# Projecting twelve value tiles with the tokens stationary instead of the weights

### What does this kernel compute?

```python
h = rms_norm(x, norm_g[l]) * (1.0 + scale[:, None, :]) + shift[:, None, :]
u = h @ w_in[l]
(m_q, m_k, m_v, m_o, m_z, m_i, m_f,
 f_q, f_k, f_v, f_z, f_f) = jnp.split(u, SPLIT_IDX, axis=-1)
...
ig = (m_i + b_igate[l]).transpose(0, 2, 1)
lf = jax.nn.log_sigmoid(m_f + b_fgate_m[l]).transpose(0, 2, 1)
h_m = jax.nn.sigmoid(m_o) * mlstm(mq, mk, m_v, ig, lf)
y_m = head_layer_norm(h_m, mlstm_norm_g[l]) * jax.nn.silu(m_z)
...
y_f = forgetting_attention(fq, fk, f_v, logf) * jax.nn.silu(f_z)
x = x + gate[:, None, :] * (jnp.concatenate([y_m, y_f], axis=-1) @ w_out[l])
```

### What does the change do?

The twelve value tiles become twelve units: three groups of 512 value features, each by four quarters of the tokens. In a unit 128 tokens of `h` are stationary and 512 value features move, so that the result is already tokens by features; a unit fills one PSUM half, one bank for each 128 tokens. Two units run interleaved, the second two contraction steps behind. The transposes, the copy to `u_copy` and VectorE's copy to the staging buffer go; ScalarE drains each bank to the staging buffer. The weights of a group (8 slices of 128 x 512, high in the room of `u_copy`, low in three other places) are replaced slice by slice once both units of the group's second pair have used a slice. The four mLSTM `z` tiles now come ahead of the values. The gate chain is no longer interleaved with tiles: ScalarE runs all its steps ahead of the first drain, GpSimd all its transfers ahead of the first unit's store.

```diff
+            NORM, GATE, VALUE = 0, 2 * G, 3 * G
+            UNITS = 3 * G
+            CONV, SILU, END = VALUE + UNITS, VALUE + UNITS + 2 * G, VALUE + UNITS + 3 * G
...
@@ sync
+                def load_value(i):
+                    group, k = divmod(i, KT)
+                    column = VALUE_COLUMNS[group]
+                    if i >= 4:
+                        sp.wait_ge(v_split, i - 3)
+                    sp.dma_start(v_land[i % 4], a["w_in"][0, k * P:(k + 1) * P, column:column + NB]).then_inc(ring_landed[i % 4], 16)
@@ gpsimd
-                store_array(TURN)
...
-                store_array(TURN + 1)
-                store_array(TURN + 2)
-                store_array(TURN + 3)
                 pool.wait_ge(step["neg_sum_ready"], 1)
...
                 pool.wait_ge(step["exponentials"], 1)
                 pool.dma_start(scratch["to_turn"], to_turn[:, :, :]).then_inc(gates_stored, 16)
+                for u in range(UNITS):
+                    store_unit(u)
@@ vector
-                def turned(par, n, j):
-                    begin(par, n, j)
-                    dve.wait_ge(post_psum, j - TURN + 1)
-                    dve.wait_ge(stored, (j + 1) * 16)
-                    dve.tensor_copy(stage[:, 0, :], flat(par)).then_inc(finished, 1)
...
+                def split_value(i):
+                    group, k = divmod(i, KT)
+                    dve.wait_ge(ring_landed[i % 4], (PAIRS_OF_TILES // RING + i // 4 + 1) * 16)
+                    if group:
+                        if k < KT - 1:
+                            dve.wait_ge(v_w_free, (group - 1) * (KT - 1) + k + 1)
+                        else:
+                            dve.wait_ge(v_done, group * TT)
+                    dve.tensor_copy(v_hi[:, k, :], v_land[i % 4]).then_inc(v_hi_ready, 1)
+                    dve.wait_ge(v_hi_ready, i + 1)
+                    dve.tensor_sub(v_lo[k], v_land[i % 4], v_hi[:, k, :].bitcast(F32)).then_inc(v_split, 1)
...
                 gate_sums()
-                turned(0, TURN // 2 + 1, TURN + 2)
                 gate_scans()
-                turned(1, TURN // 2 + 1, TURN + 3)
-                turned(0, TURN // 2 + 2, TURN + 4)
                 gate_carries()
-                turned(1, TURN // 2 + 2, TURN + 5)
-                turned(0, TURN // 2 + 3, TURN + 6)
                 gate_exponents()
...
+                for k in range(KT):
+                    split_value(KT + k)
+                    gate_sum_of(k)
+                for k in range(KT):
+                    split_value(2 * KT + k)
@@ tensor
-                        ins = pe.transpose(view[:, t, :], source[:, t * P:(t + 1) * P], ident[:, :])
...
+                def value_step(half, step):
+                    group, part, k = step // (2 * KT), step // KT % 2, step % KT
+                    unit = step // KT * 2 + half
+                    if k == 0:
+                        if unit < 2:
+                            pe.wait_ge(half_free, VALUE + 1 + half)
+                        else:
+                            pe.wait_ge(v_taken, (unit - 1) * HALF_CHUNKS)
+                    if part == 0:
+                        pe.wait_ge(v_split, group * KT + k + 1)
+                    for c in range(HALF_CHUNKS):
+                        first = (unit % 4 * HALF_CHUNKS + c) * P
+                        for h, w in ((h_hi, v_hi[:, k, :]), (h_hi, v_lo[k]), (h_lo, v_hi[:, k, :])):
+                            ins = pe.matmul(ps_u[:, half, c, :], h[:, k, first:first + P], w,
+                                            start=(k == 0 and h is h_hi and w is not v_lo[k]), stop=(k == KT - 1 and h is h_lo))
+                        if k == KT - 1:
+                            ins.then_inc(v_done, 1)
+                    if half == 1 and part == 1 and k < KT - 1:
+                        ins.then_inc(v_w_free, 1)
...
+                STEPS = UNITS // 2 * KT
+                SKEW = 2
+                for step in range(STEPS + SKEW):
+                    if step < STEPS:
+                        value_step(0, step)
+                    if step >= SKEW:
+                        value_step(1, step - SKEW)
@@ scalar
-                for j in range(TURN, TURN + 2 * G):
-                    copy(j % 2, j).then_inc(u_copied, 1)
-                    if j == TURN + 2:
                         act.wait_ge(step["added"], 1)
...
+                def take_unit(u, func):
+                    view = stage[:, 0, :].rearrange("p (j c f) -> p j c f", j=G, f=P)
+                    act.wait_ge(stored, (VALUE + u + 1) * 16)
+                    for c in range(HALF_CHUNKS):
+                        act.wait_ge(v_done, u * HALF_CHUNKS + c + 1)
+                        act.activation(view[:, :, c, :], ps_u[:, u % 2, c, :].rearrange("p (j f) -> p j f", f=P), func
+                                       ).then_inc(v_taken, 1)
+                    act.wait_ge(v_taken, (u + 1) * HALF_CHUNKS)
+                    act.sem_inc(finished, 1)
+                for u in range(2 * G):
+                    take_unit(u, ACT.Copy)
+                act.preload_act_table(ACT.Sigmoid)
+                for u in range(2 * G, 3 * G):
+                    take_unit(u, ACT.Sigmoid)
```

More of the change, by code:

```diff
@@ L187, in modulate_and_project @@
             gain_ready = sem("gain_ready")
-            u_copied = sem("u_copied")
+            v_hi_ready = sem("v_hi_ready")
+            v_split = sem("v_split")
+            v_w_free = sem("v_w_free")
+            v_done = sem("v_done")
+            v_taken = sem("v_taken")
             squared = sem("squared")
@@ L201, in modulate_and_project @@
             cleared = sem("cleared")
[L202 to L206, removed]
+            chain_loaded = sem("chain_loaded")
+            chain_stored = sem("chain_stored")
             gates_stored = sem("gates_stored")
@@ L213, in modulate_and_project @@
             G = M_HEADS
[L216 to L220, removed]
+            NORM, GATE, VALUE = 0, 2 * G, 3 * G
+            UNITS = 3 * G
+            CONV, SILU, END = VALUE + UNITS, VALUE + UNITS + 2 * G, VALUE + UNITS + 3 * G
+            TILES = END - UNITS
+            UNIT = TT // 4
+            HALF_CHUNKS = 4
+            LOADS = ((2, 2 * G - 2, F_Q + 2 * P), (GATE, G, 4 * M_W))
+            LATER_LOADS = ((VALUE, 2 * G, 0), (VALUE + 2 * G, G, F_Q + 3 * F_W))
+            VALUE_COLUMNS = (F_Q + 2 * F_W, 2 * M_W, 3 * M_W)
+            PIECES_OF_V = len(VALUE_COLUMNS) * KT
+            v_land = [w_land[:, i // 2].rearrange("p k n -> p (k n)")[:, i % 2 * NB:(i % 2 + 1) * NB] for i in range(4)]
+            v_hi = keep["v_hi"]
+            v_lo = [keep["v_lo"][:, k, :] for k in range(KT // 2)] + [
+                w[:, 0].rearrange("p k n -> p (k n)")[:, i * NB:(i + 1) * NB] for w in (w_hi, w_lo) for i in range(2)]
+            assert END == U_TILES and G == 4 and NB == G * P and UNIT == HALF_CHUNKS
             PARTS = [slice(0, (TB - 1) * NB), slice((TB - 1) * NB, SEQ)]
             fox["after"] = {"u_psum": u_psum, "half_free": half_free, "stored": stored, "w_split": w_split,
-                            "finished": finished, "gates_stored": gates_stored, "gate_stored": gate_stored,
+                            "finished": finished, "tiles": TILES, "gates_stored": gates_stored, "gate_stored": gate_stored,
                             "sigmoid_ready": sigmoid_ready}
@@ L258, in load_ada, with load_tiles @@
                 def load_ada(k):
[L259 to L274, removed]
+                    sp.dma_start(gate_piece[:, :], a["w_ada"][0, k * P:(k + 1) * P, 2 * D_MODEL:]).then_inc(ada_landed[k % 2], 16)
+                def load_tiles(first, count, column, swapped):
                     with sp.Fori(0, count // 2) as n:
@@ L278, in _ @@
                             sp.wait_ge(w_split, n * 2 + par + first - 1)
-                            load_w(par, (n * 2 + par) * P + column)
+                            load_w(1 - par if swapped else par, (n * 2 + par) * P + column)
+                def load_value(i):
[4 more added lines that the diff above has]
+                    sp.dma_start(v_land[i % 4], a["w_in"][0, k * P:(k + 1) * P, column:column + NB]).then_inc(ring_landed[i % 4], 16)
+                for load in LOADS:
+                    load_tiles(*load, False)
+                sp.wait_ge(w_split, VALUE)
+                for i in range(KT + 4):
+                    load_value(i)
+                sp.wait_ge(means_psum, 2 * G * TB)
+                load_ada(0)
+                for k in range(KT):
+                    load_value(KT + 4 + k)
+                    if k + 1 < KT:
+                        sp.wait_ge(gate_added, k + 1)
+                        load_ada(k + 1)
+                for i in range(2 * KT + 4, PIECES_OF_V):
+                    load_value(i)
+                sp.wait_ge(v_split, PIECES_OF_V)
+                load_w(1, LATER_LOADS[0][2])
+                load_w(0, LATER_LOADS[0][2] + P)
+                first, count, column = LATER_LOADS[0]
```

(191 more changed lines are left out.)

73 lines of the change are left out of this document (29 added, 44 removed).

### What did one profiled run look like?

The page is one execution under the profiler, slowest core; times in us unless marked ns, Lnnn a source line. Parts: engine busy times, 40 slices in busy tenths (PEclk is TensorE's granted clock), DMA queues, the critical chain, the costliest instruction groups (busy, mean ns, idle before and its releaser), DMA issues.

```text
span 1608.3 us, 21872 instructions
## 1 busy us (share of the span) xinstructions
PE 1539.8 (96%) x8105; PEld 1165.4 (72%) x8105; DVE 817.1 (51%) x1823; ACT 525.1 (33%) x774; POOL 173.3 (11%) x237
## 2 busy tenths in 40 slices
PE   2899999999999999999999899999999997999998
PEld 2677877878887888888888665555555555888886
DVE  5845545321222235553221576766767747676774
ACT  4742322100000022221001556565655644122220
POOL 2000000101000000000000312103112000122221
PEclk9999999999999999999999989999999999999999
DMA  9313133314322212112222534124151037666761
GB/s 342 132 31 131 70 126 130 124 44 87 104 82 93 78 67 77 62 68 105 78 78 82 156 113 135 53 56 142 40 173 51 16 82 243 162 198 174 188 191 58
DMA packets 136045, 177.90 MB, mean 111 GB/s; under 512 B 8572, under 2 KB 102920, under 8 KB 129368
## 3 DMA queue, kind: packets, MB, share of 16 engines
q1 hardware_dynamic: 128512, 129.75, 27.7%
q0 software_dynamic: 7472, 47.36, 7.8%
HBM read 116.93 MB, written 60.16 MB: 110 GB/s over the span
## 4 chain that ended last, share of the span: by engine, by line
PE 82%; DVE 7%; ACT 5%; DMA 4%; SPq 2%; issue 1%; DVEq 0%; ACTq 0%
PE a_ps_u L669 42%; PE m_ps_out L1740 11%; PE f_ps_o L1277 7%; PE f_ps_t L1252 7%; PE f_ps_s L1240 7%; PE a_ps_u L699 1%; DMA m_o_in<-scratch_arrays 1%; DMA a_ada_rows<-in_w_ada 1%; SPq L1571 1%; PE a_ps_u L692 1%; DVE u_copy L522 1%; DVE stage L530 1%; ACT work L873 1%; ACT work L875 1%; ACT work L871 1%
## 5 line engine op out<-in xcount | busy, mean ns | idle before, releaser
L669 PE MATMUL a_ps_u<-a_h_hi,w_in_hi 128*128 128x512 f32 x1120 | 443.2, 396 | 0.9 <-DVEq L494 0.9
L669 PE MATMUL a_ps_u<-a_h_lo,w_in_hi 128*128 128x512 f32 x1120 | 441.7, 394 | 0.0
L669 PE MATMUL a_ps_u<-a_h_hi,w_in_lo 128*128 128x512 f32 x1120 | 307.8, 394 | 0.0
L669 PEld LDWEIGHTS a_ps_u<-a_h_hi,w_in_hi 128*128 128x128 f32 x1120 | 210.5, 188 | 48.4 <-issue 3.2
L669 PEld LDWEIGHTS a_ps_u<-a_h_lo,w_in_hi 128*128 128x128 f32 x1120 | 210.5, 188 | 43.6
L669 PEld LDWEIGHTS a_ps_u<-a_h_hi,w_in_lo 128*128 128x128 f32 x1120 | 206.7, 188 | 44.6
L803 ACT ACTIVATE u_copy<-a_ps_u 128x2048 f32<-128x2048 f32 x28 | 52.8, 1886 | 340.6 <-PE a_ps_u L669 340.6
L412 DVE CAST w_in_hi<-w_in_land 128x1024 fp32r<-128x1024 f32 x36 | 24.9, 692 | 225.5 <-PE a_ps_u L669 165.7
L1410 ACT ACTIVATE f_probs_t<-f_ps_t 128x512 f32<-128x512 f32 (+1 forms) x128 | 65.2, 548 | 100.7 <-PE f_ps_t L1252 100.7
L537 DVE COPY stage<-a_ps_u 128x2048 f32<-128x2048 f32 x12 | 27.5, 2292 | 130.2 <-PE a_ps_u L699 130.2
L1740 PE MATMUL m_ps_out<-m_w_hi,w_in_hi 128*128 128x512 f32 x256 | 86.2, 413 | 2.0 <-DVE m_update L1893 2.0
(11 more groups left out here) (277 smaller groups left out, 2365.8 us busy)
## 6 DMA issues: line engine op xcount, KB each, us to landing
scratch_arrays<-stage POOLq DMA_DIRECT2D x27, 1024.0 KB, 4.1
w_in_land<-in_w_in SPq DMA_DIRECT2D x36, 512.0 KB, 5.5
scratch_qkT<-stage POOLq DMA_DIRECT2D x8, 2048.0 KB, 7.6
w_in_land<-scratch_arrays SPq DMA_DIRECT2D x32, 256.0 KB, 4.6
m_x_in<-in_x SPq DMA_DIRECT2D x16, 512.0 KB, 4.4
out<-m_result SPq DMA_DIRECT2D x15, 512.0 KB, 3.0
a_ada_rows<-in_w_ada SPq DMA_DIRECT2D x3, 2048.0 KB, 16.4
u_copy<-in_x SPq DMA_DIRECT2D x4, 1024.0 KB, 6.2
```

The source lines that it names most:

```text
L669: ins = pe.matmul(ps_u[:, par, b, :], w[:, k, :], h[:, k, cols], start=(k == 0 and i < 2 * len(blocks) and h is h_hi), stop=(k == KT - 1 a ...
```

### How long did it take before?

| | before |
|---|---|
| time, median of 3 (lowest to highest) | 1608.11 us (1606.14 to 1610.21) |
| the profiled execution: its time / its span | 1610.02 us / 1608.3 us |
| granted TensorE clock, mean | 0.990 |
| busy: TensorE / its weight loads | 1539.8 us (96%) / 1165.4 us (72%) |
| busy: VectorE / ScalarE / GpSimd | 817.1 us (51%) / 525.1 us (33%) / 173.3 us (11%) |
| chain that ended last: TensorE / VectorE / ScalarE / DMA | 82% / 7% / 5% / 4% |
| projection's matmuls (L669) in that chain | 42% |
| HBM read / written | 116.93 MB / 60.16 MB |

### Did it help?

The edit saved 1.1% of the run time.

| | before | after |
|---|---|---|
| time, median of 4 (lowest to highest) | 1608.16 us (1606.14 to 1610.21) | 1590.66 us (1589.60 to 1592.87) |
| the profiled execution: its time / its span | 1610.02 / 1608.3 us | 1590.28 / 1588.2 us |
| busy: TensorE / its weight loads | 1539.8 / 1165.4 us | 1515.7 / 1152.1 us |
| busy: VectorE / ScalarE | 817.1 / 525.1 us | 792.8 / 533.7 us |
| granted TensorE clock, mean | 0.990 | 0.985 |

The ratio of the times is 0.989, with a 95% interval of 0.9878 to 0.9902: 17.5 us less, or 1.1%, the interval being 15.8 to 19.6 us.

The account below looks back on a forecast made before the run. The prediction took TensorE, running matmul after matmul, to set the time where the change acts. Its terms summed as 1608.1 - 23.4 + 2 + 8 = 1594.7 us, with 1587 to 1602 us in 8 cases of 10.

Parts of the forecast that it names:

- the sixteen transposes of a tile: Value tiles on TensorE: dropping 192 transposes takes 1.95 us off each tile, 12 x 1.95 = 23.4 us off the path.
- Moving the weights instead of the tokens: Value products on TensorE: at the output product's 0.229 us a matmul, 1152 x 0.0025 = 3 us given back, counted as 2.
- the new order of the tiles: Projection: z tiles placed ahead of the values were to cost nothing.
- The wait for the gate chain: First value unit's drain: a 44 us chain, 46 with bank copies, stalls TensorE about 8 us, once.
- stores of chunk ends: Gate chain, after softplus and scans: storing the ends was put at 11 us.
- the carries and their stores: Gate chain, after the ends are loaded back: put at 5 us.
- the other steps: Rest of the gate chain: gates and their stores 9.5 us, loads 5.5, softplus and scans 4, loads back 3.5 twice, exponents 2.
- strongest rival: Every value unit: bank copies and store outlast 2.7 us, costing 2.2 us at twelve changes, 1621 us; any slower kernel 0.06.

### Why the prediction held, and which of its terms did not

The main cause of the gain is the transposes. They stood between the products of TensorE, which had no idle time there, so each value tile took 23.7 us for 21.8 us of products. The forecast put the sixteen transposes of a tile at 1.95 us, 23.4 us for twelve tiles. With the 192 transposes left out of the kernel before, and nothing else changed, it took 25.3 us less (1583.8 against 1609.08 us), and its tiles came every 21.76 us. The new layout does not need them. This term was right, in its mechanism and within half a microsecond in its size (23.9 us in the table below).

The traces locate the projection's share to a few tenths of a microsecond. The stretch runs from its second tile to its last products, by the first and the last start of the products of the two high parts. In the order of the table these are:

```profile
L669 PE MATMUL a_ps_u<-a_h_hi,w_in_hi x1120: 387/389/501, 98.2 to 905.9; 128*128 128x512 f32 x187
L669 PE MATMUL a_ps_u<-a_h_hi,w_in_hi x1120: 387/389/501, 100.3 to 884.1; 128*128 128x512 f32 x187
L703 PE MATMUL a_ps_u<-a_h_hi,w_in_hi x736: 387/389/500, 97.9 to 891.1; 128*128 128x512 f32 x184
L703 PE MATMUL a_ps_u<-a_h_hi,w_in_hi x736: 387/389/500, 98.5 to 882.3; 128*128 128x512 f32 x184
L703 PE MATMUL a_ps_u<-a_h_hi,w_in_hi x736: 387/389/500, 98.2 to 893.3; 128*128 128x512 f32 x184
```

| kernel | that stretch | against before |
|---|---|---|
| before | 807.7 us | |
| before, without transposes | 783.8 us | -23.9 |
| changed | 793.2 us | -14.5 |
| changed, first unit drained ahead of the gate chain's end | 783.8 us | -23.9 |
| changed, with a longer wait ahead of the first drain | 795.1 us | -12.6 |

Three more terms stand between that and the changed kernel: two that the forecast had, and one that it left out.

**Moving the weights instead of the tokens was to cost 2 us more; it cost nothing.** The output product, from which the price was taken (0.229 us a product), ran in a stretch of its own, of which 24 products were read. The value products ran at 0.2267 us, as those of the plain tiles, and the changed kernel with its wait removed takes 783.8 us for the stretch, to a tenth what the old operand order takes without transposes. That also leaves no cost for the new order of the tiles. Swapping the stationary and the moving operand is by itself free here, and worth nothing by itself either.

**The wait for the gate chain was to be 8 us, once; it was 6.35 us, once.** The chain took 42.3 us and not 44. Its stores of chunk ends took longer than put (14.2 against 11 us, from the end of the scans to the landing of the last), the carries and their stores less (2.6 against 5 us), and the other steps less (25.6 against 28 us), so that errors of 2 to 3 us in its terms partly cancelled. The mechanism was as said: ScalarE drained the first unit only after the chain, and TensorE stood before its third unit. The forecast's strongest rival, a wait at each of the twelve units for the bank copies and the store, some 26 us in all, did not occur; the last of ScalarE's four copies takes 0.6 us once a unit's products are done, and the other unit's step of 2.7 us covers it.

**Missing was what the wait does to the clock.** While TensorE was idle the granted clock fell to 0.50, that is 1.2 GHz, and the products behind the wait started 0.427 us apart until about 407.6 us. That cost 2.85 us beyond the wait. With nothing changed but that ScalarE drained the first unit ahead of the chain's last steps, the wait was gone, the clock stayed at 1.00 through 410 us, the value products took 9.2 us less, and the kernel 1583.42 us. The Trainium skill, TensorE: Matmul & The Clock Gate, section "Part 1: The HAM clock gate", has the same two levels and has idleness of the array lower the clock; the trace agrees (0.50 after 4.9 us without a product, 1.00 without the pause). Its section "Wait — 56ns, not 53.3ns?" gives 426.7 ns between the starts of matmuls of 512 columns at the lower level, which the trace matches with 427 ns, and 215.7 ns at the upper one, where these float32 products with a weight load each took 226.7 ns; the measurement decides.

The sum of the terms as they were is 23.9 - 6.35 - 2.85 = 14.7 us, against 13.4 us forecast and 17.5 us measured by the medians. The two terms that were too dear, by 2 us and 1.65 us, more than made up for the missing one of 2.85 us, and that they came out so near each other was luck. The forecast of 1594.7 us stood 4 us above the 1590.66 us measured; the terms explain 1.3 us of it.

**What stays open** is the rest, some 3 us of the medians. In the profiled executions it lies behind the projection, in code that the change moves only in its buffers. From the end of that stretch on they took 702.4 us before, 697.1 us changed, 698.6 us before without transposes, 703.1 us changed with the early drain and 698.4 us changed with the longer wait. The new buffers stand at both ends of that range. The time at the lower clock in that part differs too, about 31, 24, 14, 27 and 14 us in the same order (added up from stretches of 10 us), and the two longest have the most of it, though it does not order the other three. The interval of the change's gain, 15.8 to 19.6 us, lies above the 14.5 us of the stretch, so a part of the rest may be the change's own. No run isolated the new buffers.

### What carries over to other kernels?

Where TensorE has no idle time, every transpose between products is paid in full, 16 of them 1.95 us here, and choosing the stationary operand so that the result comes out in the wanted layout removes them at no cost to the products. Before moving a chain of small dependent transfers out from between tiles, add it up (42 us here) against the time until its engine is next needed on the path, and let that engine do the path's work first: one drain moved ahead of the chain's last steps took the value products from 269.6 to 260.4 us. Price a pause of TensorE above its length, since the products behind it may run at half the clock for some microseconds.

### What did the runs show of the hardware that was not expected?

The price of the clock behind a pause did not rise with the pause. In the changed kernel it was 2.85 us behind 6.35 us of idling; with ScalarE's first drain held back until the gate chain's arrays had landed in DRAM it was 1.7 us behind 9.4 us. The low level began some 5 us into the idling in the first case and about 2 us into it in the second, and ended 5.3 and 3.0 us after the products came back. This is one trace of each, so how the price varies from one execution to the next is not shown.

A store of 256 bytes, one element from each of 64 partitions, behind two like it, took 12.84 us to land in the changed kernel with no large store of the same queue in flight, and 12.6 us passed at GpSimd before the loads that read it. Before the change the same wait was 14.95 us, behind a 1 MB store. Most of it is thus not the large store's; nor are other transfers in the way, as the DMA engines' busy share was 0.00 from 378 to 388 us. In the two variants of the changed kernel it took 13.3 and 13.5 us, and the loads that read these values back 1.9 us. What in it takes the time was not tried.
